# One decoder layer on one core: when weight sums are formed by DMA, and how transposed x is laid out in DRAM

**Trace summary.** How to read it: one execution, slowest core, us unless ns; L and a number is a source line. 1 busy time by engine, 2 the same in 40 slices (tenths; PEclk the granted TensorE clock), 3 DMA queues, 4 the chain that set the end, 5 groups by cost and what they waited for, 6 DMA issues and landing times. The chain is left out here.

```text
span 1778.3 us, 34718 instructions
## 1 busy us (share of the span) xinstructions
PE 1672.7 (94%) x13909; PEld 1538.5 (87%) x13909; DVE 1137.0 (64%) x1886; ACT 734.0 (41%) x1379; POOL 291.4 (16%) x380
## 2 busy tenths in 40 slices
PE   6999999989999979999977897899999989999997
PEld 6999999978888867888743897899999989999997
DVE  6463485238877765766677768878777766545531
ACT  6433332126655554444444333433333344433431
POOL 1000000023332234223121321121121120000000
PEclk7999999999999999999988899899999999999999
DMA  6741265356978026776675661354445497665641
GB/s 181 128 108 36 56 158 168 119 204 208 276 128 160 21 100 233 241 229 236 186 129 173 203 194 60 113 174 138 137 145 165 165 309 238 199 199 182 186 127 55
DMA packets 294030, 287.48 MB, mean 162 GB/s; under 512 B 62238, under 2 KB 248182, under 8 KB 291246
## 3 DMA queue, kind: packets, MB, share of 16 engines
q1 hardware_dynamic: 266398, 179.79, 35.6%
q0 software_dynamic: 25088, 100.94, 18.4%
q10 hardware_dynamic: 2384, 4.53, 1.1%
HBM read 215.36 MB, written 107.60 MB: 182 GB/s over the span
## 5 line engine op out<-in xcount | busy, mean ns | idle before, releaser
L59 PE MATMUL pm<-ops,slots 128*128 128x258 f32 x1792 | 511.0, 285 | 19.2 <-DVE ops L3671 14.7
L60 PE MATMUL pm<-ops,slots 128*128 128x258 f32 x1792 | 509.2, 284 | 0.0
L61 PE MATMUL pm<-ops,slots 128*128 128x258 f32 x1792 | 508.2, 284 | 0.0
L59 PEld LDWEIGHTS pm<-ops,slots 128*128 128x128 f32 x1792 | 340.3, 190 | 20.3 <-DVE ops L3671 15.4
L61 PEld LDWEIGHTS pm<-ops,slots 128*128 128x128 f32 x1792 | 342.7, 191 | 0.0
L60 PEld LDWEIGHTS pm<-ops,slots 128*128 128x128 f32 x1792 | 342.6, 191 | 0.0
L59 PE MATMUL pz<-hH,winH 128*128 128x344 f32 x600 | 200.2, 334 | 1.6 <-DVE hL L845 1.6
L60 PE MATMUL pz<-hL,winH 128*128 128x344 f32 x600 | 194.1, 323 | 0.0
L61 PE MATMUL pz<-hH,winL 128*128 128x344 f32 x600 | 193.9, 323 | 0.0
L3677 DVE TENSOR_TENSOR slots<-uact,slots 128x512 fp32r<-128x512 f32 x160 | 109.7, 699 | 76.0 <-ACT slots L3497 75.8
L3497 ACT ACTIVATE slots<-uact 128x512 fp32r<-128x512 f32 x160 | 98.9, 625 | 124.7 <-DMA uact<-in_w_down_dram 37.7
(11 more groups left out here) (682 smaller groups left out, 3317.0 us busy)
## 6 DMA issues: line engine op xcount, KB each, us to landing
hidD_scratch<-onat POOLq DMA_DIRECT2D x112, 258.0 KB, 3.1
downS_scratch<-in_w_down_dram POOLq DMA_DIRECT2D x12, 2048.0 KB, 18.5
hs<-hidD_scratch SPq DMA_DIRECT2D x38, 516.0 KB, 4.9
uact<-in_w_up_dram SPq DMA_DIRECT2D x64, 256.0 KB
uact<-downS_scratch SPq DMA_DIRECT2D x64, 256.0 KB, 3.0
raw<-in_w_in_dram SPq DMA_DIRECT2D x24, 512.0 KB, 3.8
uact<-in_w_down_dram SPq DMA_DIRECT2D x48, 256.0 KB, 4.0
wo<-hidD_scratch SPq DMA_DIRECT2D x18, 516.0 KB, 4.4
```

The costliest lines, as they stand in the source:

```text
L59: nc.tensor.matmul(out, wH, mH, start=start and k == 0, stop=False)
L60: nc.tensor.matmul(out, wH, mL, start=False, stop=False)
L61: last = nc.tensor.matmul(out, wL, mH, start=False, stop=stop and k == n - 1)
```

**Starting point.**

| what | before |
|---|---|
| time, median of 3 runs | 1780.33 us (1773.07 to 1783.93) |
| time of the profiled execution | 1780.33 us |
| its span | 1778.3 us |
| its mean granted TensorE clock | 0.962 |
| TensorE matmul busy | 1672.7 us (94%) |
| VectorE busy | 1137.0 us (64%) |
| ScalarE busy | 734.0 us (41%) |
| GpSimd busy | 291.4 us (16%) |
| GpSimd's DMA queue | 100.94 MB, 18.4% of 16 engines |
| SyncE's and ScalarE's DMA queue (q1) | 179.79 MB, 35.6% of 16 engines |

**Reference program.**

```python
def trunk_layer(x, ...):
    mix, state = token_mixers(rmsnorm(x, norm1_g), ...)   # h @ w_in, then gated linear attention,
    x = x + mix @ w_out                                   # sparse attention (3 branches), matrix memory
    hid = relu(rmsnorm(x, norm2_g) @ w_up)
    x = x + (hid * hid) @ w_down
    return x, state
```

**Change tried.** There are two parts. In prompt attention each copy or sum of a form still is two transfers of 2 MB, but the four copies and the first sums of forms 0 and 1 are issued at the head of GpSimd's loop instead of between its scaling steps; the sums of forms 2 and 3 are issued at one half and at three quarters of the sliding-window steps. In the layout part, `xT` is stored in the column order in which it is read back, with the samples in four pieces of 2 columns, and each half is read back in one transfer in place of four.

```diff
 def store_x(t):
-    n = P if t < TQ else NS
     sp.wait_ge(xt_copied, 2 * t + 2)
-    sp.dma_start(xTd[:, :, t * P:t * P + n], xTr[t % 7][:, :, 0:n]).then_inc(xt_stored[min(t, 2)], 16)
+    if t < TQ:
+        at = (t // 2) * (TT // 4) + (t % 2) * P
+        sp.dma_start(xTd[:, :, at:at + P], xTr[t % 7][:, :, :]).then_inc(xt_stored[min(t, 2)], 16)
+    else:
+        for q in range(4):
+            at = (q + 1) * (TT // 4) - 2
+            sp.dma_start(xTd[:, :, at:at + 2], xTr[t % 7][:, :, 2 * q:2 * q + 2]).then_inc(xt_stored[min(t, 2)], 16)
...
-sp.wait_ge(xt_stored[2], 16 * (TQ - 1))
+sp.wait_ge(xt_stored[2], 16 * (TQ + 2))
...
-def copy_sum(f, block, n):
-    rows = slice(n * D, (n + 1) * D)
-    nc.gpsimd.dma_start(io["downS"][f, rows, :], block[rows, :], max_dma_last_dim=2048).then_inc(sums_done[f], 16)
-
-def add_sum(f, block, n):
-    rows = slice(n * D, (n + 1) * D)
+def copy_sum(f, block):
+    for n in range(2):
+        rows = slice(n * D, (n + 1) * D)
+        nc.gpsimd.dma_start(io["downS"][f, rows, :], block[rows, :], max_dma_last_dim=2048).then_inc(sums_done[f], 16)
+
+def add_sum(f, block):
     pool.wait_ge(sums_done[f], 32)
-    nc.gpsimd.dma_start(io["downS"][f, rows, :], block[rows, :], accum_op=ALU.add, max_dma_last_dim=2048).then_inc(sums_done[f], 16)
+    for n in range(2):
+        rows = slice(n * D, (n + 1) * D)
+        nc.gpsimd.dma_start(io["downS"][f, rows, :], block[rows, :], accum_op=ALU.add, max_dma_last_dim=2048).then_inc(sums_done[f], 16)
...
+copy_sum(0, down_quarter(1, 0))
+copy_sum(2, down_quarter(0, 0))
+copy_sum(1, down_quarter(0, 0))
+copy_sum(3, down_quarter(0, 1))
+add_sum(0, down_quarter(1, 1))
+add_sum(1, down_quarter(1, 0))
 sliding = [s for s in range(len(sched.steps)) if sched.steps[s][1] == WIN]
-for n in range(2):
-    copy_sum(0, down_quarter(1, 0), n)
-for n in range(2):
-    copy_sum(2, down_quarter(0, 0), n)
 for s in range(len(sched.steps)):
-    for n in range(2):
-        if s == sliding[12 + n]:
-            add_sum(0, down_quarter(1, 1), n)
-        if s == sliding[18 + n]:
-            copy_sum(1, down_quarter(0, 0), n)
-        if s == sliding[23 + n]:
-            copy_sum(3, down_quarter(0, 1), n)
-        if s == sliding[28 + n]:
-            pool.wait_ge(sums_done[0], 64)
-            add_sum(2, io["downS"][0], n)
-        if s == sliding[34 + n]:
-            add_sum(1, down_quarter(1, 0), n)
-        if s == sliding[40 + n]:
-            pool.wait_ge(sums_done[2], 64)
-            add_sum(3, io["downS"][2], n)
+    if s == sliding[len(sliding) // 2]:
+        pool.wait_ge(sums_done[0], 64)
+        add_sum(2, io["downS"][0])
+    if s == sliding[3 * len(sliding) // 4]:
+        pool.wait_ge(sums_done[2], 64)
+        add_sum(3, io["downS"][2])
     if s == ahead_at:
         gather_ahead()
     if sched.steps[s][1] == WIN:
         scale_sliding(s)
...
-def load_x(c):
-    for h in range(2):
-        q = 2 * c + h
-        sp.dma_start(x2[c][:, :, h * CQ:h * CQ + 2 * P], xT[:, :, 2 * q * P:2 * (q + 1) * P]).then_inc(x_in[c], 16)
-        sp.dma_start(x2[c][:, :, h * CQ + 2 * P:(h + 1) * CQ], xT[:, :, T + 2 * q:T + 2 * q + 2]).then_inc(x_in[c], 16)
-
-load_x(0)
+sp.dma_start(x2[0], xT[:, :, 0:2 * CQ]).then_inc(x_in[0], 16)
...
-        load_x(1)
+        sp.dma_start(x2[1], xT[:, :, 2 * CQ:4 * CQ]).then_inc(x_in[1], 16)
...
 if m == 0:
-    dve.wait_ge(x_in[c], 64)
+    dve.wait_ge(x_in[c], 16)
```

**Effect.** Slower: a run takes 2.8% more time than it did.

The changed kernel takes 1829.34 us (median of 4 runs, 1822.0 to 1833.11) against 1777.32 us before (4 runs): 1.0284 times as long, 95% interval 1.0236 to 1.0333, so 52.0 us slower. The profiled execution took 1834.37 us.

The account below looks back on a forecast made before the run. The prediction took TensorE to bound the kernel at both places changed. It summed 1780 + 36 (late scaling) + 3 (clock) - 3 (lighter x loads) = 1816 us, with a range of 1796 to 1834 us.

Parts of the forecast that it names:

- main cause: In prompt attention, GpSimd stands at two waits for copies ahead of all scaling, holding up TensorE's transposes; 36 us.
- the length of the stall: In prompt attention, scaling starts 34 to 42 us late, taken as 36, with 4.2 MB to move after 418 us.
- the layout's stores: In the x part, the extra narrow stores are early and nothing near them waits; no cost in the sum.
- its shorter estimate: In prompt attention, form 1's pair moves the 4.2 MB left after 418 us in 11 us, at 367 to 385 GB/s.
- The clock: In prompt attention, restarting TensorE at a lower granted clock costs 5 us over 33 us, of which 3 are added.
- The lighter reads: In the output projection, removing narrow 8-byte-row loads eases load waits of 4.9 and 3.4 us; 3 us credited.

**Why the prediction was right, and where it was not.**

The kernel took 1829.34 us, 52.0 us more than the 1777.32 us before, where 1816 us was forecast in a range of 1796 to 1834 us. The direction and the main cause were right, two terms of the sum were mis-sized, and one step was wrong. The sum has 36 us for the 52.0. Both large misses, the length of the stall and the layout's stores, went the same way, and the result lies 4.7 us inside the upper end of the range.

**Main cause, right.** The change cost its time because GpSimd waits twice for its own copies before it scales anything. The prediction said that GpSimd, working in program order, stands at two waits for copies ahead of its first scaling, and that TensorE then has nothing to transpose. After the change TensorE waited once for GpSimd's scaling, for 46.9 us, and GpSimd started it 46.9 us late in the stage. The new order of the sums alone, with the layout as before, cost 45.6 us. With the same eight copies sent first but both sums moved behind scaling steps the kernel took 1776.74 us against 1776.88 us, so the waits are the whole cost of that part, and no cost of the transfers shows (ratio 1.0001, 0.9978 to 1.0024). With only the wait for the first pair left ahead of the scaling it was 11.0 us slower.

**The length of the stall, too small.** The prediction had the scaling 34 to 42 us late and took 36. The last copies waited for are the pair of form 1, third in GpSimd's queue, and the sum took them as complete once the queue has moved the bytes up to their end, 12.6 MB. A scaling 36 us late starts 50.5 us after the first copy is issued. In the changed kernel the queue had moved these bytes 51.5 us after that (from 393.53 to 445 us; packets, MB, share):

```profile
q0 software_dynamic: 3174, 12.64, 71.5%
```

But the pair counted as complete only 59.8 us after the first copy was issued (453.35 - 393.53), and by then the queue had moved 15.3 MB:

```profile
q0 software_dynamic: 3854, 15.33, 75.9%
```

So 2.7 MB of what was issued behind the pair had gone through before it counted as complete, and that took 8.3 us; 1.6 us more went by with the issue of the sum (454.91 - 453.35). These two terms, which the prediction left out, are nearly all of the 10.9 us between 36 and 46.9. With the new order of the sums alone the pair was complete after 55.3 us and 14.0 MB, and TensorE's wait was 42.7 us. The Trainium skill says in "DMA: Bandwidth & Descriptors", Queues, rings and completion order, that a queue has a ring of its own on each of the 16 engines, and in Why a DMA increments its semaphore by 16 and not by 1, that these engines finish independently, so that only the full count means that all data has landed. The 2.7 MB fit that; how far the engines stood apart was not looked at, so the reason stays open. That the bytes themselves came out was in part luck. The prediction reads the first 8.4 MB as through at 418 us; the trace of before has 7.9 MB moved by then, and 8.4 MB at 422 us. And its shorter estimate, 11 us for 4.2 MB, gives GpSimd's queue the rate of all queues together.

**The clock, too large.** 3 us were added for the restart at the lower clock. The granted clock did fall to 0.50 while TensorE stood still, but attention grew by 48.0 us with 46.9 us of that the wait, so at most 1.1 us are left for everything else. The start of the stage had run at a lowered clock before too (0.84 and 0.85 from 385 to 418 us), so that much was no addition.

**The layout's stores, wrong.** In the changed layout the samples are stored in four narrow stores (rows of 8 bytes), and the prompt blocks in eight wide ones (rows of 512 bytes) at new places. This is the step that failed: "The extra narrow stores are early, and nothing near them waits." Behind them in SyncE's program stand loads that ScalarE and TensorE wait for. After the change the wait for projection weights was 20.9 us long (9.2 us before), a new one of 11.3 us for a bias appeared, and attention began 13.0 us later in the profile. The layout alone cost 6.8 us (ratio 1.0037, interval 1.0017 to 1.0057), where the prediction had it gain 3 us. Nor was it the narrow stores above all. Issued by GpSimd they left the cost at 7.6 us, while the wide stores, which the prediction didn't mention, ran at 150 to 176 GB/s in the three kernels with this layout and not at 278 GB/s, with the same 512-byte rows. Quarters 1056 bytes apart, which put every row start back on a multiple of 32 bytes, gave 267 GB/s and a kernel 2.3 us slower than before (ratio 1.0012, 0.9997 to 1.0028), though the narrow stores were still there. That the row starts are most of the 6.8 us is likely, and not shown beyond the overlap of these intervals.

**The lighter reads, about right.** 3 us were credited. The wait of 4.9 us for output weights went away, and the last stage was 2.4 us shorter in the changed kernel and 1.0 us with the layout alone. Three kernels that read each half of x back in one transfer took 800.7 to 802.1 us there, and four with the old layout 803.1 to 804.3 us, so more than "1 to 4 us" can't be said.

**The sum.** The forecast was 36 + 3 - 3 on 1780. Measured were 45.6 us for the sums and 6.8 us for the layout, together 52.4 against 52.0 us.

**What to carry to other kernels.**

An engine that hands over transfers and also computes pays for each wait with everything behind it: put the wait for a transfer behind the compute that others need, and move only the issue to the front. When the columns of a DRAM buffer are rearranged, look at the byte at which each stored row then starts, not only at how many transfers there are; padding each piece to a multiple of 32 bytes brought the rate back here. And what a store holds up is not who reads its data but what stands behind it in the same queue.

**What the runs showed of the hardware.**

- 512-byte rows stored to DRAM at starts 8, 16 or 24 bytes behind a multiple of 32 went at 150 to 176 GB/s (six of the eight wide stores start so), and at multiples of 32 at 267 to 278 GB/s, at nearly the same busy share of the DMA engines (118 to 124%). The Trainium skill's "DMA: Bandwidth & Descriptors", How a descriptor splits into AXI transactions, lets a transfer that doesn't start at a multiple of 256 bytes begin at the multiple below it, which for a row of 512 bytes is one transaction more. Most rows of the old layout start off such a multiple as well (pitch 4128 bytes), so by that rule, which the page gives for reads, an estimate has the two layouts cost about the same; the measured factor for these stores is 1.6 to 1.9.
- A pair of transfers in the middle of GpSimd's queue counted as complete only when the queue had moved 2.7 MB more than the bytes up to its end (1.5 MB with the new order of the sums alone).
- 16.8 MB of copies that kept the DMA engines full (374 and 365 GB/s) beside attention's own loads did not slow the kernel: 1776.74 against 1776.88 us.
